# Bias products moved behind the slot picks, and scans, one rounding pass and a bias split reordered, in a one-layer encoder with 32 experts

## The chip, the cores and the metric

The kernel runs on one core of a Trainium2 chip. The metric is the time of one execution on the device, in microseconds. The core has TensorE (PE, with its weight loads as PEld), VectorE (DVE), ScalarE (ACT), GpSimd (POOL) and SyncE (SP), which here issues most transfers. They run at once and wait for each other by semaphores.

## The reference

One layer on 512 rows of 1024 values: an input LayerNorm, a mixer, a LayerNorm, an expert layer, a LayerNorm. Cut to what matters:

```
def hybrid_mixer(h, w_in, b_in, ...):
    proj = h @ w_in + b_in
    lru_x, lru_gate, sq, sk, sv, bq, bk, bv = jnp.split(proj, points, axis=-1)
    y_lru = rg_lru(lru_x, lru_gate, ...)          # a linear recurrence: h[t] = a[t] * h[t-1] + u[t]
    y_swa = sliding_window_gqa(sq, sk, sv, ...)
    y_sb = stick_breaking(bq, bk, bv)              # logits, suffix sums, exp, strict causal mask, values
    y = jnp.concatenate([group_rms(y_lru, g_lru), group_rms(y_swa, g_swa), group_rms(y_sb, g_sb)], axis=-1)
    return y @ w_out + b_out

def moe_ffn(...):                                  # 32 experts, 4 for each row
    def expert_block(args):
        tok, e = args
        hb = x2[tok] @ w_exp_in[e] + b_exp_in[e]
        x_glu, x_lin = hb[:, :D_EXPERT], hb[:, D_EXPERT:]
        ...
        return act @ w_exp_out[e] + b_exp_out[e]
```

## The kernel before

**Mixer.** Each engine walks through the same list `STEPS`, written by hand, and does its own part of each step. A `job` is one product on TensorE into a PSUM bank, which ScalarE copies out (`job_copied`); a job uses the bank of the job four before. A `split` rounds a weight block to the fp32r type on ScalarE (L633) and takes the rest on VectorE (L896). Names: bq, bk, bv are the stick-breaking projections, sq, sk, sv the sliding-window ones, g the gate branch. For each of the four stick-breaking heads there are steps `z` (logits on TensorE at L1166, then ScalarE and VectorE; L862 and L866 are VectorE's softplus sum and the masking products), `s` (suffix sums on TensorE at L1177, subtracted by VectorE at L877 and L879; ScalarE's exp at L663; then GpSimd's four `affine_select` at L778, which zero the part that is not strictly causal) and `a` (values on TensorE, L1191). The linear recurrence is four scans on VectorE (L883), which stand in step `("s", 1)`. Logits of head 0 wait for the copy of bk1 (L556).

GpSimd also splits the experts' bias into three bf16 parts (`split_biases`, L762 to L769), in two halves, one behind the selects of head 2 and one behind those of head 3. The three copies of the source stand in partitions 0 to 95, one part each in 32 partitions. SP stores the parts to `bias_dram`.

**Experts.** An expert has 12 chunks of weights of 1 MB: 8 of the first matrix and 4 of the second. They come through a ring of 12 slots (`raw`); ScalarE rounds each chunk to `hi`, VectorE takes the rest `lo`, and TensorE does three products for each 128 rows (hi by hi, lo by hi, hi by lo; L1913). The loop over experts 1 to 30 is a hardware loop; `step(i)` does the first matrix of expert i, turns the rows of the next expert (`turn_x`, L1882), does the second matrix of expert i-1 and turns the hidden values (`turn_act`, L1888). `pick` (L1876, four small bf16 products that find an expert's rows) stands ahead of chunk 2 of the first matrix (`PICK_AT`). The bias is added on TensorE by four bf16 products with 4 rows each, in four strips of the array, from `bias_in` (L1949):

```
                        products(turn, c0 + c, 0, 4, 1, s_hi, s_lo, c, c == 0)
                    pe.wait_ge(bias_in_ready, 64 * (v + 1))
```

`gated` on ScalarE and `clip` on VectorE read the hidden values and wait for the semaphore that the last bias product raises. SP issues, in the order of its program, the loads of chunks (each when `lo_done` says that its slot is free) and four small transfers into `bias_in` (`bias(v, e)`, L1419), which wait until the bias before has been used.

Of the kernel before, what the change touches and what calls it, by code (L numbers as in the profile page):

```python
# [15 lines left out]
P = 128  # L16
# [9 lines left out]
E = 32  # L26
# [146 lines left out]
def split(*names):  # L173
# [5 lines left out]
         + split("bv1", "sq0") + [("lru", 0), ("decay", 0)] + jobs("bk0") + split("sq1") + jobs("bk1")  # L179
         + [("z", 0)] + jobs("bv0") + split("sk", "sv") + jobs("bv1", "u0") + [("s", 0)] + jobs("sq0", "u1") + [("z", 1)]  # L180
         + [("a", 0)] + jobs("sq1") + split("g0", "g1", "g2") + jobs("sk") + [("lru", 1), ("s", 1)] + jobs("sv")
         + split("g3") + [("z", 2)] + [("a", 1)] + jobs("u2", "g0", "w0", "w1", "w2", "w3")
# [17 lines left out]
def hybrid_layer(nc, t, out):  # L200
# [4 lines left out]
    with ctx:  # L205
# [73 lines left out]
        bias_parts = mb("bias_parts", [3 * E, 2 * F], BF16)  # L279
# [91 lines left out]
        bsrc = qbd[0:3 * E, :, :, :].rearrange("p a b c -> p (a b c)")[:, 0:F]  # L371
# [85 lines left out]
        with mix, nc.Block() as block:  # L457

            @block.sync
            def _(sp):  # L460
# [36 lines left out]
                for m in range(3):  # L497
                    sp.dma_start(bias_dram[:, :, m, :], bias_parts[E * m:E * m + E, :].rearrange("e (n c) -> e n c", n=4))\
                      .then_inc(table_out, 16)
# [17 lines left out]
            def _(act):  # L517
# [93 lines left out]
                def load_biases(h):  # L611

                    for m in range(3):
                        act.dma_start(bsrc[E * m:E * m + E, :], t["b_exp_in"][:, F * h:F * h + F]).then_inc(bsrc_in, 16)
# [124 lines left out]
            def _(pool):  # L739
# [52 lines left out]
            def _(dve):  # L792
# [65 lines left out]
                for what, n in STEPS:  # L858
# [16 lines left out]
                    elif what == "s":  # L875
# [4 lines left out]
                        if n == 1:  # L880
# [466 lines left out]
        hidden_ready, gated_ready, act_ready = sem("hidden_ready"), sem("gated_ready"), sem("act_ready")  # L1347
# [38 lines left out]
        with ex, nc.Block() as block:  # L1386

            @block.sync
            def _(sp):
# [35 lines left out]
                with sp.Fori(1, E - 1) as i:  # L1425
                    for c in range(half, IN_CHUNKS):
                        load(rows(t["w_exp_in"], i, P * c, P), i - 1, begins(1) + c)
                    for c in range(OUT_CHUNKS):
# [3 lines left out]
                    bias(i, i)  # L1432
# [52 lines left out]
            def _(act):  # L1485
# [17 lines left out]
                def gated(v):  # L1503

                    act.wait_ge(hidden_ready, v + 1)
# [19 lines left out]
                gated(0)  # L1525
                def step(i, last=False):
# [4 lines left out]
                    for c in range(IN_CHUNKS + AHEAD, EXP_CHUNKS + AHEAD):  # L1531
                        part(i - 1, begins(1) + c)
                        if c == IN_CHUNKS + AHEAD:
                            gated(i)
# [18 lines left out]
                with act.If(more > 0):  # L1553
# [3 lines left out]
                    with act.Fori(0, OVER) as n:  # L1557
# [3 lines left out]
                        gated(E + n)  # L1561
# [108 lines left out]
            def _(dve):  # L1670
# [39 lines left out]
                def clip(v):  # L1710
                    dve.wait_ge(hidden_ready, v + 1)
# [29 lines left out]
                clip(0)  # L1741
                swiglu(0)
                part(0, IN_CHUNKS + AHEAD - 1)
                def step(i, last=False):
# [6 lines left out]
                    clip(i)  # L1751
# [59 lines left out]
                with dve.If(more > 0):  # L1811
                    over_list()
                    with dve.Fori(0, OVER) as n:
# [5 lines left out]
                        clip(E + n)  # L1819
# [49 lines left out]
            def _(pe):  # L1869
# [48 lines left out]
                def first_product(v, turn, c0, pick_next=None, dummy=0):  # L1918
# [12 lines left out]
                    for c in range(IN_CHUNKS):  # L1931
# [152 lines left out]
```

## Time and profile before

| what | value |
|---|---|
| median of 3 runs | 1436.28 us (1431.79 to 1437.33) |
| the profiled execution | 1432.12 us, its span 1430.3 us |
| TensorE busy | 1394.3 us (97%) |
| VectorE busy | 1237.2 us (87%) |
| ScalarE busy | 989.1 us (69%) |
| GpSimd busy | 502.4 us (35%) |
| mean granted TensorE clock | 0.996 |
| a chunk's load, issue to landing | 7.6 us (first matrix), 7.1 us (second), median |

An engine's busy time says how much work it has, not whether the end waits for it. For that one reads, stage by stage, which engine has no idle time, and where it has some, what ended it. The mixer ends at about 275 us; the experts fill the rest, but for the last 25 us.

### The profile page before, as it was taken

Reading aid. Unit: us, or ns where it says so; the run is one execution under the profiler, and the core shown is the slowest. Engines: PE = TensorE matmul, PEld = TensorE weight load, DVE = VectorE, ACT = ScalarE, POOL = GpSimd, SP = SyncE. Lnnn points to the kernel's source line nnn. Section 1 sums busy time; section 2 is a strip of 40 time slices with the busy share of each in tenths; the row PEclk is TensorE's granted clock in tenths of the full one; section 3 lists DMA queues with packets and bytes.
Section 4 is the critical chain, followed back from the end, with each engine's and each line's share of the span. In section 5 each row is a group of like instructions: output and inputs, shape, how many; then the busy total and the mean of one; then the engine's idle time right before and its main releaser. Section 6 shows DMA issues by size and latency. Waiting matters only on the chain.

```text
span 1430.3 us, 20406 instructions
## 1 busy us (share of the span) xinstructions
PE 1394.3 (97%) x6471; PEld 1094.7 (77%) x6471; DVE 1237.2 (87%) x1033; ACT 989.1 (69%) x719; POOL 502.4 (35%) x308
## 2 busy tenths in 40 slices
PE   6999899999999999999999999999999999999996
PEld 3577645978888888888888888888888888888874
DVE  7746584899999999999999999999999999999985
ACT  4467720567777777777777777777777777777771
POOL 6001442253443333443333333334333443433002
PEclk9999999999999999999999999999999999999998
DMA  8311453699999999999999999999999999999944
GB/s 274 134 60 59 157 217 131 230 413 367 380 383 380 379 385 384 381 384 375 383 381 381 379 380 388 382 387 382 377 377 373 376 372 386 380 383 375 357 157 134
DMA packets 87170, 463.52 MB, mean 324 GB/s; under 512 B 12006, under 2 KB 26598, under 8 KB 37990
## 3 DMA queue, kind: packets, MB, share of 16 engines
q1 hardware_dynamic: 76626, 436.11, 77.5%
q0 software_dynamic: 9072, 24.39, 7.3%
q10 hardware_dynamic: 1444, 2.66, 0.7%
q8 instruction: 16, 0.26, 0.1%
q14 instruction: 12, 0.10, 0.0%
HBM read 446.02 MB, written 25.76 MB: 330 GB/s over the span
## 4 chain that ended last, share of the span: by engine, by line
PE 78%; DVE 1%; DVEq 0%; issue 0%; ACT 0%; ACTq 0%
PE banks L1913 73%; PE banks L1882 2%; PE banks L1888 2%; PE banks L1949 1%; DVE raw L1841 0%; PE banks L1876 0%; DVE stats L1856 0%; DVE glu_lin L1712 0%; DVEq L1857 0%; DVE raw L1834 0%; DVEq L1716 0%; PE banks L1895 0%; ACT hi L1491 0%; PE banks L2018 0%; DVE glu_lin L1718 0%
## 5 line engine op out<-in xcount | busy, mean ns | idle before, releaser
L1677 DVE TENSOR_TENSOR lo<-raw,hi 128x2048 fp32r<-128x2048 f32 x383 | 863.6, 2289 | 68.5 <-ACT hi L1491 66.8
L1491 ACT ACTIVATE hi<-raw 128x2048 fp32r<-128x2048 f32 x382 | 729.6, 1919 | 243.2 <-PE banks L1913 243.2
L1913 PE MATMUL banks<-hi,x_hi 128*128 128x512 f32 x1040 | 285.2, 395 | 2.9 <-DVE glu_lin L1712 1.5
L1913 PE MATMUL banks<-lo,x_hi 128*128 128x512 f32 x1040 | 278.9, 389 | 0.0
L1913 PE MATMUL banks<-hi,x_lo 128*128 128x512 f32 x1040 | 278.8, 389 | 0.0
L1594 POOL TENSOR_SCALAR sel<-cst,rank_e 128x128 bf16<-128x128 f32 x120 | 212.7, 1784 | 132.5 <-issue 132.5
L1913 PEld LDWEIGHTS banks<-lo,x_hi 128*128 128x128 f32 x1040 | 195.2, 188 | 41.2
L1913 PEld LDWEIGHTS banks<-hi,x_lo 128*128 128x128 f32 x1040 | 195.3, 188 | 41.1
L1913 PEld LDWEIGHTS banks<-hi,x_hi 128*128 128x128 f32 x1040 | 190.4, 188 | 39.8 <-issue 3.5
L1614 POOL DMA_INDIRECT acc_dram<-ye,dst_row x31 | 49.9, 1610 | 363.8 <-ACT ye L1512 363.8
L1913 PE MATMUL banks<-hi,a_hi 128*128 128x512 f32 x496 | 156.2, 396 | 0.0
L1913 PE MATMUL banks<-hi,a_lo 128*128 128x512 f32 x496 | 153.2, 390 | 0.0
L1913 PE MATMUL banks<-lo,a_hi 128*128 128x512 f32 x496 | 153.1, 390 | 0.0
L1913 PEld LDWEIGHTS banks<-lo,a_hi 128*128 128x128 f32 x496 | 93.1, 188 | 20.1
L1913 PEld LDWEIGHTS banks<-hi,a_lo 128*128 128x128 f32 x496 | 93.1, 188 | 19.7
L1913 PEld LDWEIGHTS banks<-hi,a_hi 128*128 128x128 f32 x496 | 90.8, 188 | 17.4 <-issue 0.2
L1588 POOL COPY rank_e<-rank 128x4 f32 (+1 forms) x30 | 53.7, 1790 | 91.4 <-PE banks L1876 91.4
L1605 POOL DMA_INDIRECT xg<-h_dram,dst_row x32 | 36.4, 1138 | 102.8 <-PE banks L1882 101.1
L1597 POOL COPY tok<-gate_parts 128x12 bf16 (+1 forms) x30 | 67.0, 2234 | 6.2 <-issue 5.9
L1205 PE MATMUL banks<-raw,y 128*128 128x512 f32 x128 | 55.6, 592 | 0.0
L1512 ACT ACTIVATE ye<-banks,slot 128x1024 f32<-128x1024 f32 x31 | 34.6, 1116 | 24.8 <-PE banks L1913 24.8
L778 POOL TENSOR_SCALAR_AFFINE_SELECT raw<-raw 128x128 f32<-128x128 f32 x16 | 9.3, 613 | 120.4 <-ACT raw L663 120.4
(310 smaller groups left out, 1334.7 us busy)
## 6 DMA issues: line engine op xcount, KB each, us to landing
raw<-in_w_exp_in SPq DMA_DIRECT2D x256, 1024.0 KB, 7.6
raw<-in_w_exp_out SPq DMA_DIRECT2D x128, 1024.0 KB, 7.1
raw<-in_w_in SPq DMA_DIRECT2D x9, 1024.0 KB, 9.0
raw<-in_w_out SPq DMA_DIRECT2D x4, 1024.0 KB, 5.0
x<-in_x SPq DMA_DIRECT2D x4, 512.0 KB, 6.0
res_dram<-x SPq DMA_DIRECT2D x4, 512.0 KB, 9.5
x<-res_dram SPq DMA_DIRECT2D x4, 512.0 KB, 6.9
h_dram<-x SPq DMA_DIRECT2D x4, 512.0 KB, 2.6
```

The costliest lines, as they stand in the source:

```text
L1205: last = pe.matmul(psum[:, b + h, :], y[:, k, P * i:P * i + P], w[:, :, k, :], start=(k == IN_ORDER_K[0]), stop=(k == IN_ORDER_K[-1]))
L1491: act.activation(hi[:, c0 % PARTS, :], raw[:, ring_slot(c0), :], ACT.Copy).then_inc(hi_done, 1)
L1512: act.activation(ye[:, :].rearrange("p (a n) -> p a n", a=2), psum[:, 4:6, :], ACT.Copy, scale=slot[:, col, 1:2]).then_inc(y_scaled, 1)
L1588: pool.tensor_copy(rank_e[:, :], rank[:, :, bass.ds(e, 1)].rearrange("p i a -> p (i a)"))
L1594: pool.tensor_scalar(sel[:, i, :], cst[:, C_IOTA:C_IOTA + SLOTS], rank_e[:, i:i + 1], None, ALU.is_equal)
L1597: pool.tensor_copy(tok[:, :, 6:9], gate_parts[:, :, :, bass.ds(e, 1)].rearrange("p i m a -> p i (m a)"))\
L1605: pool.indirect_dma_start(xg[:, :], None, h1_dram, bass.IndirectOffsetOnAxis(ap=dst_row[:, col:col + 1], axis=0), bounds_check=SEQ - 1, oo ...
L1614: pool.indirect_dma_start(acc_dram, bass.IndirectOffsetOnAxis(ap=dst_row[:, col:col + 1], axis=0), ye[:, :], None, compute_op=ALU.add).the ...
L1677: dve.tensor_tensor(lo[:, c0 % PARTS, :], raw[:, ring_slot(c0), :], w_hi.bitcast(F32), ALU.subtract).then_inc(lo_done, 1)
L1882: last = pe.transpose(psum[:, 6 + k // 4, P * (k % 4):P * (k % 4) + P], xg[:, P * k:P * k + P], ident)
L1888: last = pe.transpose(psum[:, 6 + k // 4, P * (k % 4):P * (k % 4) + P], lin[:, P * k:P * k + P], ident)
L1913: last = pe.matmul(psum[:, bank + n, :], s[:, k, :], w[:, at:at + 512], start=(first and m == 0 and new), stop=(closes and m == steps - 1 ...
```

## The change

1. **Bias products.** They stand behind `pick`, ahead of chunk 2's products (for expert 0 behind `turn_x`, ahead of chunk 6), and no longer behind the eight chunks. The last products of the eighth chunk now close the sums, and `gated` and `clip` wait for `chunk_used`.
2. **Bias rows.** In the loop SP asks for them behind the four loads of the first matrix, not behind twelve.
3. **Scans.** A step of its own behind the rounding of g3.
4. **One rounding pass.** `split("sq1")` stands behind job bk1.
5. **Bias parts.** The three parts stand in partitions 0, 64 and 96, so that parts two and three can be done in one operation; one operation fewer in each half.

```diff
 STEPS = ...
-         + split("bv1", "sq0") + [("lru", 0), ("decay", 0)] + jobs("bk0") + split("sq1") + jobs("bk1")
+         + split("bv1", "sq0") + [("lru", 0), ("decay", 0)] + jobs("bk0", "bk1") + split("sq1")
...
-         + split("g3") + [("z", 2)] + [("a", 1)] + jobs("u2", "g0", "w0", "w1", "w2", "w3")
+         + split("g3") + [("scan", 0), ("z", 2)] + [("a", 1)] + jobs("u2", "g0", "w0", "w1", "w2", "w3")
...
+        PART_ROWS = [0, 2 * E, 3 * E]
...
-                    pool.tensor_copy(parts, bsrc)
+                    pool.drain()
+                    pool.tensor_copy(parts[0:E, :], bsrc[0:E, :])
+                    pool.drain()
+                    last = pool.tensor_copy(parts[PART_ROWS[1]:P, :], bsrc[PART_ROWS[1]:P, :])
                     for m in range(1, 3):
-                        for k in range(m, 3):
-                            rows = slice(E * k, E * k + E)
-                            pool.drain()
-                            pool.tensor_tensor(bsrc[rows, :], bsrc[rows, :], parts[rows, :], ALU.subtract)
-                            pool.drain()
-                            last = pool.tensor_copy(parts[rows, :], bsrc[rows, :])
+                        rows = slice(PART_ROWS[m], P)
+                        pool.drain()
+                        pool.tensor_tensor(bsrc[rows, :], bsrc[rows, :], parts[rows, :], ALU.subtract)
+                        pool.drain()
+                        last = pool.tensor_copy(parts[rows, :], bsrc[rows, :])
...
-                        if n == 1:
+                    elif what == "scan":
                             dve.drain()
                             for c in range(LRU_TILES):
                                 dve.tensor_tensor_scan(xc[:, c, :], t_a[:, c, :], t_x[:, c, :], 0.0, ALU.mult, ALU.add)
...
                     if not is_first(v):
-                        sp.wait_ge(hidden_ready, v)
+                        sp.wait_ge(bias_used, v)
...
                     for c in range(half, IN_CHUNKS):
                         load(rows(t["w_exp_in"], i, P * c, P), i - 1, begins(1) + c)
+                    bias(i, i)
                     for c in range(OUT_CHUNKS):
                         load(pairs(i - 1, c), i - 1, begins(1) + IN_CHUNKS + c)
                     for c in range(half):
                         load(rows(t["w_exp_in"], i + 1, P * c, P), i - 1, begins(2) + c)
-                    bias(i, i)
...
-                def gated(v):
-
-                    act.wait_ge(hidden_ready, v + 1)
+                def gated(v, turn, c0):
+
+                    act.wait_ge(chunk_used, stream(turn, c0) + IN_CHUNKS)
...
-                        products(turn, c0 + c, 0, 4, 1, s_hi, s_lo, c, c == 0)
-                    pe.wait_ge(bias_in_ready, 64 * (v + 1))
-                    if is_first(v):
-                        pe.wait_ge(one_ready, 1)
-                    for n in range(4):
-                        r = slice(32 * n, 32 * n + 4)
-                        last = pe.matmul(psum[:, n, :], one_row[r, :], bias_in[r, :], start=False, stop=True)
-                    last.then_inc(hidden_ready, 1)
+                        if c == (TURN_AT if is_first(v) else PICK_AT):
+                            pe.wait_ge(bias_in_ready, 64 * (v + 1))
+                            if is_first(v):
+                                pe.wait_ge(one_ready, 1)
+                            for n in range(4):
+                                r = slice(32 * n, 32 * n + 4)
+                                last = pe.matmul(psum[:, n, :], one_row[r, :], bias_in[r, :], start=False, stop=False)
+                            last.then_inc(bias_used, 1)
+                        products(turn, c0 + c, 0, 4, 1, s_hi, s_lo, c, c == 0, c == IN_CHUNKS - 1)
```

The same on the engines. First TensorE in the loop over experts, before: the last products of the first matrix, the bias products, the turning of the next expert's rows, and the second matrix.

```order
L1913 MATMUL banks<-hi,x_hi 128x512 x4
L1913 MATMUL banks<-lo,x_hi 128x512 x4
L1913 MATMUL banks<-hi,x_lo 128x512 x4
L1944 REGISTER_ALU
L1949 MATMUL banks<-bias_in,one_row 128x512 x4
L1880 REGISTER_ALU
L1882 MATMUL banks<-cst,xg 128x128 x8
```

Now, in the same loop, chunk 1's last products, the pick (`tok`, `sel`), the bias products and chunk 2's first ones (line numbers are those of the changed kernel):

```order
L1916 MATMUL banks<-hi,x_lo 128x512 x4
L1879 MATMUL banks<-tok,sel 128x9 x4
L1947 REGISTER_ALU
L1952 MATMUL banks<-bias_in,one_row 128x512 x4
L1904 REGISTER_ALU
L1916 MATMUL banks<-hi,x_hi 128x512 x4
L1916 MATMUL banks<-lo,x_hi 128x512 x4
```

The bias products went from the end of the eight chunks to the place between the pick and chunk 2.

VectorE in the mixer, between the subtraction of the second head's suffix sums and the next head's softplus sum, before (the four-fold row in the middle is the scans) and now:

```order
L877 TENSOR_TENSOR raw<-raw,banks 128x512
L879 TENSOR_TENSOR raw<-raw,banks 128x768
L883 SCALAR_TENSOR_TENSOR raw<-raw 128x512 x4
L896 TENSOR_TENSOR w_low<-raw,y_halves 128x8x128
L862 SCALAR_TENSOR_TENSOR raw<-raw 128x1280
```

```order
L880 TENSOR_TENSOR raw<-raw,banks 128x512
L882 TENSOR_TENSOR raw<-raw,banks 128x768
L899 TENSOR_TENSOR w_low<-raw,y_halves 128x8x128
L886 SCALAR_TENSOR_TENSOR raw<-raw 128x512 x4
L865 SCALAR_TENSOR_TENSOR raw<-raw 128x1280
```

The scans and the rest of g3's rounding have changed places. GpSimd's first half of the bias split, between the selects of heads 2 and 3, before and now:

```order
L762 CAST bias_parts<-qbd 96x1024
L767 TENSOR_TENSOR qbd<-qbd,bias_parts 32x1024
L769 CAST bias_parts<-qbd 32x1024
L767 TENSOR_TENSOR qbd<-qbd,bias_parts 32x1024
L769 CAST bias_parts<-qbd 32x1024
L767 TENSOR_TENSOR qbd<-qbd,bias_parts 32x1024
L769 CAST bias_parts<-qbd 32x1024
```

```order
L764 CAST bias_parts<-qbd 32x1024
L766 CAST bias_parts<-qbd 64x1024
L770 TENSOR_TENSOR qbd<-qbd,bias_parts 64x1024
L772 CAST bias_parts<-qbd 64x1024
L770 TENSOR_TENSOR qbd<-qbd,bias_parts 32x1024
L772 CAST bias_parts<-qbd 32x1024
```

Seven operations have become six, two of them on 64 partitions.

## Rows read from the trace of the kernel before

**Rows 1.** Busy us by stage (instructions), then granted clock, transfers' share, GB/s.

```profile
core 0: us, PE busy (x) PEld busy (x) DVE busy (x) ACT busy (x) POOL busy (x), PEclk, DMA share, GB/s
300.00:1300.00 1000.00, 999.46 (x4774) 816.40 (x4775) 928.21 (x653) 757.14 (x455) 392.31 (x227) 1.00 1.00 380
```

**Rows 2.** Chain of work, one expert: start us, us, what.

```profile
745.87 0.33 PE banks L1949 x4
...
747.22 10.93 PE banks L1913 x48
758.15 0.87 PE banks L1888 x8
...
781.38 1.02 PE banks L1882 x8
```

**Rows 3.** Timeline of TensorE, same expert: start us, us, line, operation, tiles, shapes.

```profile
764.44 1.18 PE L1913 MATMUL banks<-hi,x_hi 128*128 128x512 f32 x4
765.46 1.08 PE L1913 MATMUL banks<-lo,x_hi 128*128 128x512 f32 x4
...
779.99 1.07 PE L1913 MATMUL banks<-hi,x_lo 128*128 128x512 f32 x4
780.99 0.39 PE L1949 MATMUL banks<-bias_in,one_row 4*128 4x512 bf16 x4
```

**Rows 4.** Timeline of TensorE, the last expert.

```profile
1378.91 0.39 PE L1949 MATMUL banks<-bias_in,one_row 4*128 4x512 bf16 x4
1379.23 0.73 PE L1913 MATMUL banks<-hi,a_hi 128*128 128x512 f32 x2
1379.80 0.63 PE L1913 MATMUL banks<-lo,a_hi 128*128 128x512 f32 x2
```

**Rows 5.** Timeline of SP's queue: its request for the bias rows.

```profile
765.12 1.56 SPq L1419 DMA_DIRECT2D bias_in<-bias_dram  x4
```

**Rows 6.** TensorE's waits, 70 to 200 us: total us, times, longest us.

```profile
PE banks L1113 <- ACT raw L707: 3.0, 3, 2.2
PE banks L1177 <- DVE raw L866: 2.7, 1, 2.7
PE banks L1191 <- POOL raw L778: 2.4, 1, 2.4
PE banks L1166 <- ACT raw L556: 1.6, 1, 1.6
```

**Rows 7.** Timeline of ScalarE: the copy of bk1.

```profile
76.94 0.67 ACT L556 ACTIVATE raw<-banks,vec 128x512 f32<-128x512 f32 x1
```

**Rows 8.** Timelines of GpSimd, ScalarE and VectorE about the scans; [idle before <- what ended it].

```profile
124.89 4.69 POOL L778 TENSOR_SCALAR_AFFINE_SELECT raw<-raw 128x128 f32<-128x128 f32 x4 [25.98 <-ACT raw L663]
...
178.07 1.02 POOL L778 TENSOR_SCALAR_AFFINE_SELECT raw<-raw 128x128 f32<-128x128 f32 x4 [7.16 <-ACT raw L663]
...
125.74 1.05 ACT L633 ACTIVATE y_halves<-raw 128x1024 fp32r<-128x1024 f32 x1
...
123.60 4.66 DVE L883 TENSOR_TENSOR_SCAN raw<-raw 128x512 f32<-128x512 f32 x4
...
136.05 1.49 DVE L862 SCALAR_TENSOR_TENSOR raw<-raw 128x1280 f32<-128x1280 f32 x1 [6.62 <-ACT raw L660]
```

**Rows 9.** Timelines of GpSimd and VectorE about the split of the bias.

```profile
158.42 1.03 POOL L762 CAST bias_parts<-qbd 96x1024 bf16<-96x1024 f32 x1 [0.41 <-PE banks L1148]
159.61 2.13 POOL L767 TENSOR_TENSOR qbd<-qbd,bias_parts 32x1024 f32<-32x1024 f32 x1
...
137.61 0.90 DVE L866 TENSOR_TENSOR raw<-raw,cst 128x128 f32<-128x128 f32 x4
...
165.32 2.37 DVE L862 SCALAR_TENSOR_TENSOR raw<-raw 128x1280 f32<-128x1280 f32 x1 [8.19 <-ACT raw L660]
167.76 3.50 DVE L866 TENSOR_TENSOR raw<-raw,cst 128x128 f32<-128x128 f32 x4
```

**Rows 10.** TensorE's timeline behind the mixer's waits, and a stage's clock (columns as in rows 1).

```profile
192.90 25.91 PE L1205 MATMUL banks<-raw,y 128*128 128x512 f32 x60
...
258.00:266.00 8.00, 7.78 (x62) 7.50 (x61) 5.73 (x18) 5.57 (x6) 1.37 (x1) 0.79 0.97 356
```

More of the change, by code:

```diff
@@ L278, in hybrid_layer @@
         half_b4 = rounded("half_b4", [P, KD, P])
-        bias_parts = mb("bias_parts", [3 * E, 2 * F], BF16)
+        bias_parts = mb("bias_parts", [P, 2 * F], BF16)
         rel_sb = mb("rel_sb", [4, NREL])
@@ L369, in hybrid_layer @@
         chunk_of = {name: (g, half) for g, names in enumerate(IN_JOBS) for half, name in enumerate(names)}
-        bsrc = qbd[0:3 * E, :, :, :].rearrange("p a b c -> p (a b c)")[:, 0:F]
+        PART_ROWS = [0, 2 * E, 3 * E]
+        bsrc = qbd[:, :, :, :].rearrange("p a b c -> p (a b c)")[:, 0:F]
         x_in = [sem(f"x_in{i}") for i in range(NT)]
@@ L497, in _ @@
                 for m in range(3):
-                    sp.dma_start(bias_dram[:, :, m, :], bias_parts[E * m:E * m + E, :].rearrange("e (n c) -> e n c", n=4))\
+                    sp.dma_start(bias_dram[:, :, m, :], bias_parts[PART_ROWS[m]:PART_ROWS[m] + E, :].rearrange("e (n c) -> e n c", n=4))\
                       .then_inc(table_out, 16)
@@ L613, in load_biases @@
                     for m in range(3):
-                        act.dma_start(bsrc[E * m:E * m + E, :], t["b_exp_in"][:, F * h:F * h + F]).then_inc(bsrc_in, 16)
+                        act.dma_start(bsrc[PART_ROWS[m]:PART_ROWS[m] + E, :], t["b_exp_in"][:, F * h:F * h + F]).then_inc(bsrc_in, 16)
                 for what, n in STEPS:
@@ L1346, in hybrid_layer @@
         b_out_in, gateT_ready, gateT_copied = sem("b_out_in"), sem("gateT_ready"), sem("gateT_copied")
-        hidden_ready, gated_ready, act_ready = sem("hidden_ready"), sem("gated_ready"), sem("act_ready")
+        bias_used, gated_ready, act_ready = sem("bias_used"), sem("gated_ready"), sem("act_ready")
         aT_ready, a_hi_done, a_lo_done = sem("aT_ready"), sem("a_hi_done"), sem("a_lo_done")
@@ L1524, in _ @@
                         x_part(1)
-                gated(0)
+                gated(0, 0, 0)
                 def step(i, last=False):
@@ L1533, in step @@
                         if c == IN_CHUNKS + AHEAD:
-                            gated(i)
+                            gated(i, i - 1, begins(1))
                         if c == IN_CHUNKS + AHEAD + (1 if last else 0):
@@ L1560, in _ @@
                             part(n, MAIN + c)
-                        gated(E + n)
+                        gated(E + n, n, MAIN)
                         a_part(E - 1 + n)
@@ L1707, in a_part, with clip @@
                                       a_hi[:, :, :].bitcast(F32), ALU.subtract).then_inc(a_lo_done, 1)
-                def clip(v):
-                    dve.wait_ge(hidden_ready, v + 1)
+                def clip(v, turn, c0):
+                    dve.wait_ge(chunk_used, stream(turn, c0) + IN_CHUNKS)
                     dve.tensor_scalar(by_run(lin), of_run(psum[:, 2:4, :]), 1.0 + SW_LIMIT, 1.0 - SW_LIMIT, ALU.min,
@@ L1740, in _ @@
                 x_part(1)
-                clip(0)
+                clip(0, 0, 0)
                 swiglu(0)
@@ L1750, in step @@
                         part(i - 1, begins(1) + c)
-                    clip(i)
+                    clip(i, i - 1, begins(1))
                     for c in range(IN_CHUNKS + AHEAD, EXP_CHUNKS + AHEAD):
@@ L1818, in _ @@
                             part(n, MAIN + c)
-                        clip(E + n)
+                        clip(E + n, n, MAIN)
                         swiglu(E + n)
```

## Prediction

> **What bounds the kernel now.** Begin with a plain question: does TensorE ever wait in the long expert stage? The busy times by stage answer it. From 300 to 1300 us TensorE is busy 999.46 of 1000 us at full granted clock; VectorE, second, has 928 [rows 1]. So the stage lasts as long as TensorE's instructions, whatever the others do. The chain of work shows one expert's period there: from the end of one expert's bias products (745.87 + 0.33) to the start of the next turning of x behind such products (781.38) 35.18 us pass, and nearly all of it is L1913, the products [rows 2]. 30 of the 32 experts look like this. What can be won there is only what the four bias products cost on TensorE, and then the timeline of TensorE around them is the view to read [rows 3, 4].
>
> In the mixer, up to about 200 us, TensorE does wait. Its waits from 70 to 200 us, longest first, are the second view: 3.0 us for ScalarE's squares (L707), 2.7 us for VectorE's masked products (L866), 2.4 us for GpSimd's selects (L778), 1.6 us for ScalarE's copy of a key projection (L556) [rows 6]. The change touches what stands ahead of the last three. For each, the timeline of the engine that is waited for says why it was late.
>
> **The bias products.** Price at the old place, out of the chain: 0.33 us for themselves, and the eight transposes behind them take 1.02 where the same eight at L1888, with no bias ahead, take 0.87; so 0.48 us an expert [rows 2]. What makes it up: 48 products take 10.93 us [rows 2], so a group of four has a pitch of 0.91 us, and one that starts at 779.99 should end its turn at 780.90, yet the bias starts at 780.99. That is 0.09 for going from the full array to four strips of 4 rows [rows 3]. In the last expert products follow directly, 0.32 us after the bias starts [rows 4].
>
> The price at the new place is not in this trace, so I bound it. Now the products start at 764.44 right behind the pick [rows 3]. If the same change to strips costs 0.09 there and the way back 0.32, the price is 0.41. Products also start slowly after such a change (two take 0.57 in place of 0.46 [rows 4]), but those behind the pick already do (four take 1.02 in place of 0.91 [rows 3]), so that is not paid again. 0.48 less 0.41 is 0.07; each of these differences is read to one or two hundredths and the errors add, so I take 0.05 us, 1.5 us over 30 experts. Ends: if pick and bias follow each other without the 0.09 and the rest costs 0.33, the gain is 0.15 an expert, 4.5 us; if the slow start is paid in full again, the price is 0.52 and the change loses 0.04 an expert, 1.2 us. I choose near the middle because the 0.09 was paid by the only strip products that the trace has, whatever stands ahead. `gated` and `clip` now wait for the last product and not for the bias behind it, which makes them earlier; TensorE doesn't wait for them [rows 1], so that is worth nothing. The first expert (no pick, a turning of x ahead) and the last (no pick at all) pay about the same at either place.
>
> The Trainium skill says the same against the change: its page TensorEngine Tiling (Array Packing), section Tiling Modes, has it that changing the tiling mode drains TensorE. By that rule both switches remain at the new place, and the sum keeps the 0.09 and the way back; without the rule it would be the 4.5 us end. The trace agrees with the rule at the old place (0.09); no run yet shows the new one.
>
> **The rows of the bias.** SP now asks for them behind four loads of the first matrix, that is eight loads earlier in its queue. It waits there for the previous expert's bias products, and all later loads stand behind that wait. Before, it asked at 765.12 for products at 780.99: 15.9 us ahead [rows 3, 5]. Eight of twelve loads a period are 23.5 us; the use moves 16.6 us earlier (780.99 to 764.44); so the lead becomes 22.8 us. The wait itself asks for products at 764.44 less a period, 729.25, and is reached at 741.6: passed already. Cost nothing, covered by 12 us. Only in the first round is SP truly held, until expert 0's bias; the loads behind are those of a ring that holds twelve chunks, used several chunks later.
>
> **The key copy.** ScalarE copied bk0, then rounded sq1's weights, then copied bk1 at 76.94 (0.67 us); TensorE, which had finished bk1, was waiting for it [rows 6, 7]. Of the 1.6 us that it waits, the copy's own 0.67 stays and some 0.1 for the handing over of bk1 and of the copy: 0.8 us to gain. The rounding, which a pass at 125.74 prices at 1.05 us [rows 8], follows while TensorE does the logits; if sq1's products came before it was done, they would wait that long, but there stand bv0, bv1 and sq0 between. Ends 0 and 0.95.
>
> **The scans.** GpSimd's four selects (L778) take 4.69 us at 124.89 and 1.02 us at 178.07. During the first, VectorE runs the scans (123.60 to 128.26) [rows 8]. Behind the change VectorE goes to g3's rounding rest instead, for which ScalarE's pass at 125.74 (1.05 us) must end; until 126.8 VectorE is idle. So the selects end near 125.9. TensorE is there at 129.63 less its wait of 2.4, about 127.3 [rows 6]: the wait vanishes, 2.3 us, with 1.4 us to spare. What is late next? The scans now run from about 128.0 to 132.7. The following VectorE work (136.05, after 6.6 us idle) hangs on ScalarE, which waited for the same TensorE work, so it comes about 2.2 us earlier, near 133.8: still behind the scans. Low end 1.2 us, if that ScalarE work cannot follow.
>
> **The bias parts.** GpSimd's split has one operation fewer: cast, cast, difference, cast, difference, cast for cast and three pairs. The pitch of a cast is 1.19 us (158.42 to 159.61) and the difference takes 2.13 [rows 9], pitch about 2.26. VectorE's masked products behind it (L862, L866) take 2.37 and 3.50 us at 165.32, while the same take 1.49 and 0.90 at 136.05 and 137.61 [rows 8, 9]: the split is in their way. In the old clock the new split has its second difference from 164.25 to 166.4 and its last cast left. L862 starts at 165.32, is held to 166.4 and ends near 167.8, as before (167.69). Then the cast (1.0) and the four products (0.9) share what remains: L866 ends between 168.7 and 169.8, before at 171.26. I take the late end, the cast going first: 1.5 us of the 2.7. Ends 0.4 (a difference on 64 rows costs a microsecond more) and 2.6.
>
> The second half of the split runs while TensorE does 60 products in 25.91 us without idle [rows 10]; nothing is won there, and that stretch also shows that gains ahead of it pass through whole. ScalarE's squares (3.0 us) stay.
>
> **Sum.** 0.8 + 2.3 + 1.5 + 1.5 = 6.1 us. The profiled execution took 1432.12 us, so 1426.0; it is 4.2 us under the median, 1436.28, of three runs that lie 5.5 us apart, and on that scale the forecast is 1430.2 us, 0.42% less. Half a per cent, 7.2 us, is about what a measurement of this kernel can tell from no change.
>
> **Rivals.**
> (a) *Bias cheap* (the 4.5 us end): 0.8 + 2.3 + 1.5 + 4.5 = 9.1, 1427.2 us. For it: the strips and the pick have the same type and the pick is short. Against: the 0.09 and 0.32 above. Chance 0.13.
> (b) *The mixer's waits only move*: TensorE reaches the next engine earlier and waits there. ScalarE's squares are the candidate, already 3.0 us. If only 1.5 of 4.6 us pass through: 1.5 + 1.5 = 3.0, 1433.3 us. Against: the chain to the squares starts at the very work that gets earlier. Chance 0.15.
> (c) *Bias dear* (0.52 an expert): 4.6 less 1.2 = 3.4, 1432.9 us. For it: chunk two's products lose the weights loaded ahead behind the pick. Chance 0.12.
> (d) *Slower*: bias rows late. The wait stands now between chunks one and two, with all products behind it. It decides from 22.8 us between request and landing; each 0.5 us more costs 15 us over 30 experts, so the change turns slower than before from 23.0 us on (6 us lost), and 23.5 us would give about 1430.2 + 21 = 1451 us. Against: nothing in the trace was ever late there. Chance 0.04.
>
> The granted clock is an unknown beside these: from 258 to 266 us it has a mean of 0.79 [rows 10], part of the stretch at 1.2 GHz, about 1.7 us. TensorE has just done small products between waits there; the shifted program may meet this again, not at all, or on longer products: 1.7 us either way.
>
> **How the numbers follow.** The forecast has 0.56, with 1427.5 to 1433 us as its own range. The range 1424.5 to 1436.8 takes in (a), (b), (c) and the clock, and leaves (d). Faster by over 0.5% means under 1429.1 us: most of (a) and some 0.4 of the forecast's share, 0.34. Slower by over 0.5%: (d) and a little of the clock, 0.05. Within 0.5%: 0.61.
>
> **What would show it.** Right: the expert's period goes from 35.18 to 35.13 us; the wait for L778 vanishes from TensorE's waits; that for L866 falls from 2.7 to about 1.2; that for L556 from 1.6 to 0.8; the end of the mixer's dense stretch comes 4.6 us earlier. Wrong would be a new wait of TensorE ahead of the bias products, a period at or over 35.18, or a longer wait for the squares.

## The result and the profile after

| what | before | after |
|---|---|---|
| median of 5 runs each | 1433.55 us (1431.79 to 1437.33) | 1424.46 us (1423.27 to 1426.33) |
| ratio, with 95% interval | | 0.993 (0.9915 to 0.9945) |
| the profiled execution and its span | 1432.12, 1430.3 us | 1424.46, 1422.6 us |

The change is faster by 0.7%, 9.1 us of the medians; the forecast was 0.42%, within half a per cent, and the measured time lies just under the range. The two profiled executions are 7.7 us apart. So there are two questions: where the traces' 7.7 us come from, where 6.1 were expected, and where the medians' other 1.4 us come from.

First TensorE's waits from 65 to 200 us, the view of [rows 6], of the kernel after (its lines are a few numbers higher):

```profile
engine line waited for: us in total, times, longest us
PE banks L1116 <- ACT raw L708: 3.0, 3, 2.2
PE banks L1180 <- DVE raw L869: 0.9, 1, 0.9
PE banks L1169 <- ACT raw L557: 0.8, 1, 0.8
```

The wait for the selects is gone, that for the masked products went from 2.7 to 0.9 us, that for the key copy from 1.6 to 0.8, and the wait for the squares stayed at 3.0. All but the second are as forecast; the second was put at 1.2.

Behind them stand GpSimd's timeline and VectorE's of the kernel after (start us, us, what; the idle time before in brackets), to be laid beside [rows 8, 9]:

```profile
123.59 1.02 POOL L781 TENSOR_SCALAR_AFFINE_SELECT raw<-raw 128x128 f32<-128x128 f32 x4 [25.98 <-ACT raw L664]
...
159.19 1.04 POOL L772 CAST bias_parts<-qbd 64x1024 bf16<-64x1024 f32 x1
160.37 2.15 POOL L770 TENSOR_TENSOR qbd<-qbd,bias_parts 32x1024 f32<-32x1024 f32 x1
162.65 2.12 POOL L772 CAST bias_parts<-qbd 32x1024 bf16<-32x1024 f32 x1
```

```profile
125.52 1.23 DVE L899 TENSOR_TENSOR w_low<-raw,y_halves 128x1024 fp32r<-128x1024 f32 x1 [3.31 <-ACT y_halves L634]
126.84 4.57 DVE L886 TENSOR_TENSOR_SCAN raw<-raw 128x512 f32<-128x512 f32 x4
132.50 1.49 DVE L865 SCALAR_TENSOR_TENSOR raw<-raw 128x1280 f32<-128x1280 f32 x1 [1.08 <-ACT raw L661]
...
161.39 2.47 DVE L865 SCALAR_TENSOR_TENSOR raw<-raw 128x1280 f32<-128x1280 f32 x1 [8.20 <-ACT raw L661]
163.94 1.57 DVE L869 TENSOR_TENSOR raw<-raw,cst 128x128 f32<-128x128 f32 x4
```

The selects take 1.02 us where they took 4.69 beside the scans; the scans take 4.57 alone and took 4.66, so GpSimd alone paid for the meeting. The scans end at 131.4, 1.1 us ahead of VectorE's next work: nothing new is late. The split is still in the way of VectorE, but less: L869 takes 1.57 us where L866 took 3.50, and GpSimd's last cast, of 32 rows, takes 2.12 where the one of 64 rows at 159.19 takes 1.04, so the two shared the time. The Trainium skill (SBUF — State Buffer, section Who interferes with whom) has a VectorE instruction with two inputs in SBUF contend with a GpSimd one that reads SBUF, because the second input comes through a read interface that the two engines share. Both pairs here are such, and the traces agree with it: 4.69 against 1.02 us, and 3.50 against 0.90.

Then one expert in the chain of work of the kernel after, for [rows 2], and TensorE's timeline about the pick, for [rows 3]:

```profile
739.65 0.87 PE banks L1885 x8
...
757.75 0.10 PE banks L1879 x4
757.85 0.33 PE banks L1952 x4
758.17 16.57 PE banks L1916 x72
774.74 0.87 PE banks L1885 x8
```

```profile
757.59 0.26 PE L1879 MATMUL banks<-tok,sel 128*128 128x9 bf16 x4
757.78 0.40 PE L1952 MATMUL banks<-bias_in,one_row 4*128 4x512 bf16 x4
758.11 1.20 PE L1916 MATMUL banks<-hi,x_hi 128*128 128x512 f32 x4
```

From turning to turning 35.09 us pass (774.74 less 739.65), where before it was 35.18 and 35.13 was forecast. The turning (L1885) costs 0.87 now in place of 1.02, and the four bias products still cost their 0.33 at the new place. SP asks for the bias rows of these products at 733.73, 24.0 us ahead (22.8 were forecast), and TensorE never waits for them.

Last the tail. TensorE's wait for the last hidden values, before and after:

```profile
PE banks L1888 <- DVE glu_lin L1718: 0.4, 1, 0.4
```

```profile
PE banks L1891 <- DVE glu_lin L1721: 0.9, 1, 0.9
```

In the last expert VectorE's hidden values come late, whenever TensorE gets there, so part of what TensorE gains there it waits for again.

**The account of the traces.** The shift of equal TensorE instructions between the two, by their start times: 0.5 us by 17 us, in the first turnings of x, which no edit touches; 0.8 at the key copy; 2.5 at the scans; 1.8 at the bias parts. That makes 5.7 us where the expert stage begins. There 29 periods give 0.0935 each, 2.7 us; the first expert takes 0.25 us longer (31.67 to 31.93 between its turnings) and the last gives back 0.5. So the bias edit is worth 2.0 us net, and the sum is 0.5 + 0.8 + 2.5 + 1.8 + 2.0 = 7.6 of 7.7.

Two things must be known about this sum. The first 0.5 belongs to the two runs and not to the kernels: in the twelve profiles of this document the first product behind the turnings starts anywhere from 16.70 to 17.74 us, in before at 17.39, in after at 16.88, in the two other kernels with the old mixer at 17.05 and 16.84. And both profiles have one stretch of about 3.4 us at 1.2 GHz ahead of the experts (mean clock 0.72 from 260 to 266 us before, 0.72 from 254 to 260 after), so up to there no difference of the clock stands in the 7.7.

In the first expert TensorE waits, behind the first matrix, for VectorE's work on the hidden values (1.5 us in both kernels). From the turning to the first product behind that wait 8.33 us pass before (292.21 to 300.54) and 8.52 after (286.44 to 294.96): most of the 0.25 us lies there.

### The profile page after: what moved, and what is told of

Same layout as the page of the kernel before. It is cut to its first block, busy times and chain, and to the rows that moved or that the text cites. A ratio compares the mean times of both kernels' runs of the same rounds, so it can differ in the third digit from the quotient of the medians.

```text
span 1422.6 us, 20404 instructions
## 1 busy us (share of the span) xinstructions
PE 1390.6 (98%) x6471; PEld 1097.9 (77%) x6471; DVE 1231.9 (87%) x1033; ACT 985.5 (69%) x719; POOL 492.8 (35%) x306
## 4 chain that ended last, share of the span: by engine, by line
PE 79%; DVE 1%; DVEq 0%; issue 0%; ACT 0%; ACTq 0%
PE banks L1916 74%; PE banks L1891 2%; PE banks L1885 2%; PE banks L1952 1%; DVE raw L1844 0%; PE banks L1879 0%; DVE stats L1859 0%; DVE glu_lin L1715 0%; DVEq L1860 0%; DVE raw L1837 0%; DVEq L1719 0%; PE banks L1898 0%; ACT hi L1494 0%; PE banks L2022 0%; DVE glu_lin L1721 0%
## 5 line engine op out<-in xcount | busy, mean ns | idle before, releaser
L1597 POOL TENSOR_SCALAR sel<-cst,rank_e 128x128 bf16<-128x128 f32 x120 | 202.7, 1701 | 153.0 <-issue 153.0
L1617 POOL DMA_INDIRECT acc_dram<-ye,dst_row x31 | 59.6, 1922 | 363.1 <-ACT ye L1515 363.1
L781 POOL TENSOR_SCALAR_AFFINE_SELECT raw<-raw 128x128 f32<-128x128 f32 x16 | 5.6, 386 | 121.0 <-ACT raw L664 121.0
```

The costliest lines, as they stand in the source:

```text
L1597: pool.tensor_scalar(sel[:, i, :], cst[:, C_IOTA:C_IOTA + SLOTS], rank_e[:, i:i + 1], None, ALU.is_equal)
L1617: pool.indirect_dma_start(acc_dram, bass.IndirectOffsetOnAxis(ap=dst_row[:, col:col + 1], axis=0), ye[:, :], None, compute_op=ALU.add).the ...
```

## The experiments

My theory at the start of the experiments: the mixer edits are worth 5 us and the bias edit some 2; the rest of the medians' 9.1 us has another cause. Rival: the bias edit is worth 4 us or more. The runs were taken in three sets of rounds, each with the kernel before beside it; its medians there were 1433.25 (rows one to four), 1434.40 (mixer edits alone to two further moves) and 1433.34 us (the last two rows).

| kernel | median, us (runs) | ratio to the kernel before of the same rounds | expert's period, us |
|---|---|---|---|
| bias edit alone | 1431.14 (10) | 0.9987 (0.9973 to 1.0001) | 35.093 |
| after, bias left out | 1413.49 (1) | one run | 34.680 |
| after, bias ahead of chunk 5 | 1430.98 (1) | one run | 35.253 |
| after, rows requested at the old place | 1745.3 (1) | one run | about 45.8 |
| mixer edits alone | 1426.54 (4) | 0.9951 (0.9932 to 0.9970) | 35.187 |
| after, scans at the old place | 1427.72 (5) | 0.9949 (0.9933 to 0.9966) | 35.093 |
| after, old bias parts | 1427.62 (8) | 0.9958 (0.9945 to 0.9971) | 35.093 |
| after, two further moves | 1422.21 (4) | 0.9915 (0.9896 to 0.9934) | 35.093 |
| before, products in one wait | 1432.21 (11) | 0.9990 (0.9981 to 0.9999) | 35.187 |
| two further moves, products in one wait | 1421.80 (5) | 0.9912 (0.9898 to 0.9925) | 35.093 |

**The bias edit alone.** The changed kernel with the three mixer edits undone:

```diff
-         + ... jobs("bk0", "bk1") + split("sq1")
+         + ... jobs("bk0") + split("sq1") + jobs("bk1")
-         + split("g3") + [("scan", 0), ("z", 2)] ...
+         + split("g3") + [("z", 2)] ...
-        PART_ROWS = [0, 2 * E, 3 * E]
+        PART_ROWS = [0, E, 2 * E]
...
```

> Kernel before with the bias products, their rows and the waits of gated and clip changed; the mixer's three edits undone. Theory (local prices): the expert's period goes from 35.187 to 35.093 us, 2.7 us over 29 periods; the first and the last expert give some 0.6 us of it back, so the span is about 2.0 us under before and TensorE's waits in the mixer stay as before (L778 2.4, L866 2.7, L556 1.6). Rival (the bias carries what my sum missed): 4 us or more under before.

1431.14 against 1433.25 us: 2.1 us of the medians, with an interval that touches 1 at one end and ends at 3.9 us at the other, just short of the rival's 4. The period of 35.093 settles it: with the account above (2.7 less 0.25 less 0.5) the theory stands, the rival is out.

The profile of this kernel, whose mixer is that of the kernel before, shows one thing more. It is of one of its longer runs (1434.34 us, mean clock 0.993), and its clock fell three times where the profile of the kernel before has no fall, each time behind a wait of TensorE: 2.4 us for the selects, 2.7 for the masked products, 2.3 for the squares. Its windows (columns as in [rows 1]; the third from the end is the granted clock):

```profile
130.00:133.00 3.00, 3.00 (x7) 1.68 (x6) 0.00 (x0) 0.00 (x0) 0.00 (x0) 0.50 0.00 0
174.00:177.00 3.00, 3.00 (x10) 2.26 (x9) 2.05 (x4) 2.70 (x5) 0.00 (x0) 0.50 0.92 365
188.00:191.00 3.00, 3.00 (x5) 1.33 (x4) 1.14 (x2) 0.18 (x1) 0.00 (x0) 0.50 0.00 0
```

Its expert stage begins 4.0 us later than in the profile of before (first turning at 296.24 against 292.21), though its first products start 0.3 us earlier; so the three falls cost some 1.5 us each.

**What the products cost, at three places.** The bias left out, and the bias ahead of chunk 5, where no pick stands:

```diff
-                            for n in range(4):
-                                ...
-                            last.then_inc(bias_used, 1)
+                            pe.sem_inc(bias_used, 1)
```

```diff
-                        if c == (TURN_AT if is_first(v) else PICK_AT):
+                        if c == (TURN_AT if is_first(v) else 5):
```

> Changed kernel without the bias products (the bias is left out of the hidden values). It prices both places at once. Theory: the products cost 0.41 us an expert at the new place, so the period falls from 35.093 to 34.68 us, and the old price was 35.187 less that, 0.51. Rival (the pick pays for both, so that the bias is nearly free there): period 34.85 us or more, new price 0.25 or less.

> Changed kernel with the bias products ahead of chunk 5 and not behind the pick (expert 0 as in the changed kernel). Theory (two changes of the array's form, and a slow start of the products that the pick has paid already): the period rises by 0.11 us to 35.20, span 3.3 us longer than the changed kernel. Rival (the place does not matter as long as it is inside the first matrix): 35.09 us.

The period without any bias, 34.680 us, gives the price by subtraction: 0.507 us at the old place (35.187), 0.413 behind the pick (35.093), 0.573 ahead of chunk 5 (35.253). TensorE's timeline at that last place:

```profile
804.22 1.07 PE L1916 MATMUL banks<-hi,x_lo 128*128 128x512 f32 x4
805.22 0.39 PE L1952 MATMUL banks<-bias_in,one_row 4*128 4x512 bf16 x4
805.55 1.20 PE L1916 MATMUL banks<-hi,x_hi 128*128 128x512 f32 x4
806.59 0.62 PE L1916 MATMUL banks<-lo,x_hi 128*128 128x512 f32 x2
```

The group behind the bias starts its successor 1.04 us later (805.55 to 806.59) and not 0.91. Behind a pick this slow start is there anyhow (758.11 to 759.14 in the kernel after, and in [rows 3] without a bias), so here the bias pays for it and behind the pick it doesn't. That was the prediction's argument, and 0.11 us was expected of it: the place behind the pick is worth 0.16 us against an ordinary one. This run is 6.5 us over the kernel after, where 3.3 were expected; 4.8 of that are 30 times 0.16, and its profile also has a fall of the clock that after's has not (mean 0.66 from 178 to 182 us).

**The rows requested late.** SP asks for them behind twelve loads, as before, with the products at the new place:

```diff
-                    bias(i, i)
                     for c in range(OUT_CHUNKS):
                         ...
+                    bias(i, i)
```

> Changed kernel with the request for the bias rows back behind twelve loads. Theory: SP then asks about 0.7 us after TensorE has come to the bias products, so TensorE waits in each of 30 experts for the request and the landing, 2 to 8 us each, unless the loop as a whole makes up for a part; span 60 to 240 us longer. Rival (the request's place is idle, the rows were early enough anyway): no wait, span as the changed kernel's.

TensorE's timeline in one expert of that kernel, then its windows (the columns of [rows 1]):

```profile
711.85 0.26 PE L1879 MATMUL banks<-tok,sel 128*128 128x9 bf16 x4
720.96 0.61 PE L1952 MATMUL banks<-bias_in,one_row 4*128 4x512 bf16 x4 [8.85 <-DMA bias_in<-bias_dram]
721.50 2.08 PE L1916 MATMUL banks<-hi,x_hi 128*128 128x512 f32 x4
```

```profile
700.00:710.00 10.00, 10.00 (x50) 8.38 (x49) 9.55 (x7) 8.12 (x6) 1.82 (x1) 1.00 0.87 322
710.00:720.00 10.00, 2.11 (x13) 1.48 (x11) 6.37 (x3) 3.27 (x2) 1.96 (x2) 0.85 1.02 318
720.00:730.00 10.00, 9.04 (x30) 6.84 (x31) 0.94 (x1) 1.97 (x2) 2.44 (x5) 0.64 0.43 179
```

321 us more than after, more than the expectation's top. The waits themselves are 251.8 us in 30. The rest is the clock: it falls inside each wait (mean 0.85 from 710 to 720 us), and behind it TensorE runs at 1.2 GHz for some microseconds (mean 0.64 from 720 to 730 us, the four products 2.08 us in place of 1.20). So the second part of the change is needed, and a wait of TensorE can cost more than its length. Rival (d) itself, with the request moved, was far off: here the rows land 8.3 us after the request (712.65 to 720.96), and the kernel after asks 24.0 us ahead.

**The mixer edits alone, and each of two undone.**

> Kernel before with the three mixer edits (key copy, scans, bias parts) and the bias products as before. Local prices of the two traces: 0.79 + 2.52 + 1.82 = 5.1 us. Theory of the clock (TensorE's granted clock falls to half for some microseconds behind the longer waits in the mixer in some runs, and the edits take these waits away): the runs have a mean clock of 0.995 or more, none at 0.991 to 0.993 where before has several, and the median falls by 6 to 7 us, more than the local prices. Rival (the falls are as frequent without the waits): clock and spread of runs as before, median 5 us less.

> Changed kernel with the scans back in the step of the second head's suffix sums. Local price: the wait of TensorE for the selects is back at 2.4 us, span 2.5 us longer, and the selects take 4.7 us again. Theory of the clock: also some runs with a fall of the clock right behind that wait, so the median is 2.5 to 4 us over the changed kernel's. Rival: 2.5 us and the changed kernel's spread.

> Changed kernel with the bias parts split by seven operations as before. Local price: the wait for the masked products goes from 0.9 to 2.7 us, span 1.8 us longer. Theory of the clock: some runs with a fall of the clock behind that wait, median 1.8 to 3 us over the changed kernel's. Rival: 1.8 us and the changed kernel's spread.

The mixer edits alone take 7.9 us off the median, where their traced waits are 5.1 and 6 to 7 were expected; the interval of the ratio reaches from 4.3 to 9.8 us, so 5.1 alone is not excluded. The scans at the old place bring back the 2.4 us wait for the selects and lie 3.3 us over the median of after; the old bias parts bring back the wait of 2.8 us and lie 3.2 over it. But after was not run in these rounds. Each taken against the kernel before of its own rounds (9.1 us for after, 6.7 and 6.8 here), the two cost 2.4 and 2.3 us, so the medians do not show that either costs more than its wait. With the scans at the old place no run of five has a mean clock of 0.994 or less: the falls expected there did not come.

In the profile with the old bias parts, 4.5 us longer than after's, the clock falls twice, behind the wait for the masked products and behind that for the squares; its windows, and those of the kernel after in the same stretches (third column from the end: the granted clock):

```profile
168.00:172.00 4.00, 4.00 (x15) 2.96 (x14) 2.70 (x5) 3.00 (x5) 0.00 (x0) 0.57 1.06 372
182.00:186.00 4.00, 3.98 (x6) 1.70 (x7) 1.83 (x3) 0.35 (x1) 0.00 (x0) 0.57 0.00 0
```

```profile
168.00:172.00 4.00, 3.50 (x15) 2.11 (x14) 2.56 (x4) 3.97 (x5) 0.00 (x0) 1.00 1.02 409
182.00:186.00 4.00, 3.71 (x13) 1.88 (x12) 3.93 (x2) 1.75 (x3) 0.00 (x0) 1.00 0.00 0
```

Products of one size show it: the two of 128x384 take 1.44 us there (at 168.50) and 0.81 in the kernel after (at 166.76). A mean of 0.57 over 4 us is some 3.4 us at 1.2 GHz, and the two falls together account for the 2.6 us that the longer wait leaves over. The second of them is not the bias parts' work: a fall behind the squares stands also in four profiles with the new parts (bias left out, bias ahead of chunk 5, scans at the old place, two further moves).

That made a second theory: the clock falls to 1.2 GHz behind the mixer's waits in some runs and not in others; it is this that spreads the runs of before over 5.9 us (1431.4 us at a mean clock of 0.996, 1437.3 at 0.991), and the bias parts end most of it. Counting runs with a mean clock of 0.994 or less: 26 of 58 with the old parts (before 19 of 40 whose clock is shown, bias edit alone 3 of 10, old parts in after 4 of 8), 0 of 23 with the new ones (after 5, mixer edits alone 4, scans at the old place 5, the two versions with further moves 9). The bound of 0.994 was chosen with the runs in sight, so the count is an argument and not yet a test.

**Two further moves.** Both halves of the split behind the last selects, so that neither stands beside masked products, and in the last expert VectorE's hidden values ahead of a chunk's rounding rest:

```diff
-                    if h >= 2:
-                        split_biases(h - 2)
+                    if h == 3:
+                        split_biases(0)
+                        split_biases(1)
...
+                        if last and c == IN_CHUNKS + AHEAD:
+                            swiglu(i)
                         part(i - 1, begins(1) + c)
-                        if c == IN_CHUNKS + AHEAD:
+                        if not last and c == IN_CHUNKS + AHEAD:
                             swiglu(i)
```

> Changed kernel with two more edits. First, both halves of the bias split stand behind the selects of head 3: the wait for the masked products (0.9 us) should vanish, unless the group norm's operations with two inputs, which the split now meets, come too late for the projection. Second, in the last expert the gated product on VectorE stands ahead of a chunk's rest: the wait of TensorE for it (0.9 us) should vanish. Span 1.8 us under the changed kernel, or 0.9 if the group norm takes the first gain back.

TensorE's waits from 65 to 200 us, and VectorE's timeline with the split out of its way:

```profile
PE banks L1117 <- ACT raw L708: 2.6, 3, 2.2
PE banks L1170 <- ACT raw L557: 0.8, 1, 0.8
PE banks L1129 <- ACT y L587: 0.5, 1, 0.5
```

```profile
161.47 1.49 DVE L866 SCALAR_TENSOR_TENSOR raw<-raw 128x1280 f32<-128x1280 f32 x1 [8.19 <-ACT raw L661]
163.03 0.90 DVE L870 TENSOR_TENSOR raw<-raw,cst 128x128 f32<-128x128 f32 x4
```

The waits for the masked products and for the last hidden values are gone, each worth 1.1 us of shift, and the masked products take the 0.90 us that they take alone. The median is 1422.21, and the span 2.1 us under that of after, where 1.8 was expected. In its profile one fall of the clock behind the squares gave 1.4 us back; the fall that after has from 254 to 260 us is missing in it, which makes up for that.

**Products in a wait.** The second theory was argued from counts, so it was tried by itself: the kernel before, with products in the wait for the masked products, which shorten nothing; and the version with the two moves, with products in its wait for the squares:

```diff
                     pe.wait_ge(sp_ready, h + 1)      # ahead of it, in the fourth head:
+                        pe.wait_ge(z_logs, 4)
+                        for _ in range(3):
+                            pe.matmul(psum[:, 4, :], ident, cst[:, 0:512], start=True, stop=True)
```

```diff
+                        if g == NORM_ORDER[1]:
+                            for _ in range(2):
+                                pe.matmul(bank, ident, cst[:, 0:512], start=True, stop=True)
                         pe.wait_ge(y_sq, normed_by(g))
```

> The kernel before, with one thing added: in TensorE's 2.7 us wait for VectorE's masked products of the fourth head it does three products of 512 columns (about 0.86 us each) whose sums are overwritten. The wait itself does not get shorter: the products behind it can start no earlier. Theory, the granted clock: in some runs the clock goes to 1.2 GHz behind that idle time, and the kernel before spreads from 1431.6 to 1437.3 us because of it; with TensorE busy there, nearly all runs lie at a mean clock of 0.995 or over and the median falls by 1 to 2.5 us against the kernel before of the same rounds, with the top of the runs near 1434. Rival, the time lost is the waits alone: the median stays within 0.5 us of the kernel before or rises by the 0.1 us that the last filler may be late, and about as many runs as before have a mean clock of 0.994 or less (19 of 43 had).

> The version with both halves of the bias split behind the last selects (1422.21 us median, its profile has one stretch of 3.4 us at half clock, behind TensorE's wait of 2.2 us for ScalarE's squares at 176 us, which gave back 1.4 us), with two products of 512 columns (1.7 us, sums overwritten) added in that wait. Theory, the granted clock: the stretch at half clock at 179 us is gone from the profile and the median falls by 0.5 to 1.4 us, to 1420.8 to 1421.7. Rival: the clock's fall there has nothing to do with the wait; it stays or moves and the median is within 0.4 us of 1422.2.

TensorE's timeline in the kernel before with products in the wait:

```profile
168.42 1.23 PE L1125 MATMUL banks<-cst,affine 128*128 128x128 f32 x8 [0.49 <-ACT y L586]
169.49 2.74 PE L1178 MATMUL banks<-cst 128*128 128x512 f32 x6
172.07 1.02 PE L1181 MATMUL banks<-raw,cst 128*128 128x512 f32 x2
```

The useful products start 2.58 us behind the first added one, at 172.07, 0.6 us after VectorE is done with the masked products (at 171.48), where before it was 0.05 us: the added ones shorten nothing and are a little late themselves. Still the median falls by 1.1 us, to 1432.21 against 1433.34, and the highest run from 1437.06 to 1433.89. One run in 11 has a mean clock of 0.994 or less, against 7 of 15 of the kernel before beside it. So the clock theory passes the test, though narrowly (the interval of the ratio ends at 0.9999, and 1 of 11 against 7 of 15 could still be chance): a busy TensorE in that place is worth some 1.1 us on the median, with no wait shortened. The one fall ahead of the experts in this profile stands behind another wait, that for the selects (mean 0.57 from 130 to 134 us).

In the other kernel the fall is gone from the profile. Its windows and, below, those of the version without the added products:

```profile
175.00:179.00 4.00, 3.63 (x18) 2.09 (x17) 3.91 (x3) 2.92 (x7) 3.61 (x3) 1.00 0.51 213
179.00:182.00 3.00, 3.00 (x10) 1.51 (x9) 3.00 (x3) 0.69 (x1) 2.83 (x2) 1.00 0.00 0
```

```profile
175.00:179.00 4.00, 1.82 (x9) 1.11 (x8) 3.91 (x4) 2.44 (x6) 3.72 (x3) 1.00 0.33 137
179.00:182.00 3.00, 3.00 (x5) 1.11 (x4) 3.00 (x2) 0.69 (x1) 2.87 (x2) 0.50 0.00 0
```

The spans differ by 1.2 us (1419.3 and 1420.5). The medians differ by 0.4 only (1421.80 and 1422.21), at the edge of what the rival allowed, so on the time this one is inconclusive. Nor does the one profile prove that the products did it: the profiles of after and of the mixer edits alone have no fall there either, with nothing added.

## Why the prediction was wrong

The direction and the mechanisms of the four gains held; the forecast was 0.42% and the larger chance, 0.61, stood on "within 0.5%", and the time fell 0.7%.

- **Key copy**, 0.8: measured 0.8.
- **Scans**, 2.3: measured 2.5. The wait vanished and nothing took its place, as argued; rival (b) is out, the wait for the squares stayed at 3.0.
- **Bias parts**, 1.5, the late end taken: measured 1.8. VectorE and GpSimd shared the time, instead of the cast going first.
- **Bias products**, 1.5 (0.05 by 30): measured 0.094 by 29, 2.7, less 0.25 in the first expert and 0.5 in the last, 2.0 net. The new place costs the 0.41 that the prediction gave it. The old one was read as 0.48 and was 0.507: the price from the chain stopped at the turning, and the 48 products behind it took 10.93 us too [rows 2], 0.03 more than the 10.90 of the kernel after. And 0.07 was rounded down to 0.05. That the first and last expert would "pay about the same at either place" failed: in both, TensorE waits for VectorE's hidden values. The rule of the Trainium skill (TensorEngine Tiling (Array Packing), section Tiling Modes) that a change of mode drains TensorE agrees with these prices: the end without it, 0.33, was not reached. Rivals (a) and (c) are out.
- **Bias rows**, nothing: measured nothing, with a lead of 24.0 us in place of 22.8; when the request stays late, 10.7 us an expert, 8.4 of them the wait.

These four terms make 7.1 us in place of 6.1, and 0.5 more came in the first 17 us, by luck of the two runs. By the traces alone the forecast was 1426.0 and the run took 1424.46: an error of 1.5 us, and the range, moved down to that scale by the same 4.2 us (1420.3 to 1432.6), takes it in. **The step that failed is the scale:** "it is 4.2 us under the median, 1436.28, of three runs that lie 5.5 us apart, and on that scale the forecast is 1430.2 us". It carried the 4.2 us over to the changed kernel as if they were a constant. 2.7 of them were chance, for the median of five runs is 1433.55 and not 1436.28. The other 1.4 separate the median of before from its profiled run, and the change took them away: the median of after is its profiled run, 1424.46. What the runs show in its place is the clock: longer runs of before have a lower mean clock, the same mixer was caught with three falls of some 1.5 us each behind its waits, and no run of 23 with the new bias parts is as low as 26 of 58 with the old ones. The prediction had the clock as "1.7 us either way", one fall with no sign, and that very fall, at 258 us, was met again by the profile after; it should have asked why three runs of one program lie 5.5 us apart, and whether an edit touches the reason. What one sees in the result is the sum: 7.7 us of the traces and 1.4 between median and profile, which the falls of the clock explain best.

**Left open.** No run of before at 0.991 was profiled; that its falls stand behind these waits is inferred from the bias edit alone, which has the same mixer, and there they stand behind three waits, so how much of the spread is due to the masked products alone is not shown. Why one run has falls and the next has none is not known, nor why the start of the program differs by a microsecond from run to run.

## What to carry to other kernels

Before putting a forecast on a median, ask what spreads the runs: if it is the clock behind waits of TensorE, an edit that shortens the wait takes the spread away too, and a profiled execution at the fast end shows nothing of that. A small product that changes the array's shape is cheapest where something already breaks the flow, and a run with it left out prices it better than neighbouring rows. Where an operation takes four times as long beside another engine's, first try the order: two moves in the list of steps (key copy and scans) gave 3.3 of the 7.7 us, and a third, both halves of the split behind the last selects, brought the masked products from 1.57 to 0.90.

## What the hardware showed that was not expected

- Waits of TensorE of some 2 to 3 us in the mixer are followed in some runs by about 3.4 us at 1.2 GHz, in others of the same program not. At 1.5 us each, as in the kernel with the bias edit alone, some four such falls more would part 1431 from 1437 us (an estimate). Waits of 8.4 us on the mean, in the kernel with late rows, are followed by the low clock in every expert (products of 2.08 us for 1.20), and cost 10.7 us each.
- Products whose sums nobody reads, in a wait that cannot be shortened, took 1.1 us off the median (1433.34 to 1432.21, ratio 0.9990, 0.9981 to 0.9999, so narrowly clear of no change).
- Four strip products of 0.33 us cost 0.41, 0.51 or 0.57 us by their place.
